# Interleaved tables, an earlier load and a later solve in an eight-core hybrid decoder layer

## The chip, the cores and the metric

The kernel runs on the 8 cores of one Trainium2 chip. Each core computes 128 of the 1024 positions of the output and does not talk to the others. The metric is the device time of the slowest core in microseconds (us), as the median of several executions.

## The reference, cut to what matters

One layer: RMSNorm and a modulation by a conditioning vector, one combined input projection, two token mixers (stick-breaking attention, and a gated DeltaNet), a merge with an output projection, and a gated MLP with a short convolution. All is fp32. The change is in the DeltaNet branch and in what leads to it:

```
shift1, scale1, ... = split(silu(c) @ w_ada + b_ada)
h = modulate(rmsnorm(x, norm1_w), shift1, scale1)          # (1024, 1024)
proj = h @ w_in                                            # q, k, v of both mixers, gates
dn_qkv = silu(causal_dwconv(dn_qkv, dn_conv_w))            # width 4
# per chunk of 64 positions and head (8 heads, key 64, value 128):
decay = where(incl, exp(gcum_i - gcum_j), 0)
L = where(strict, (k beta) k^T * decay, 0)
T = inverse(I + L)
u = T (v beta);  w = T (k beta exp(gcum))
intra = where(incl, q k^T * decay, 0)
for each chunk:
    v_new = u - w state
    o = (q exp(gcum)) state + intra v_new
    state = state * exp(g_last) + (k exp(g_last - gcum))^T v_new
```

Each core runs the recurrence over all positions before its own ones (positions ahead of the sequence are zeros under a mask), and keeps the outputs of its own only.

## The kernel before, in words

Four stages run one behind the other, each a block with a queue of instructions for every engine, written out by hand, and with semaphores between them. A stage ends in a barrier.

`project_a` (to about 175 us) adds up the columns `mod` of the modulation from `w_ada` (VectorE multiplies a 128x1024 piece by a value of `c` and adds it to `acc`; TensorE turns `acc` into columns in `columns`), normalises and scales x, splits it into a high and a low part (`h_hi`, `h_lo`, `hf`), and multiplies nine blocks of `w_in` by it in `product`. A weight block is loaded into `raw`, split by ScalarE (`split`, the high part) and by VectorE or GpSimd (`low`), and multiplied three times (high by high, high by low, low by high). `FIRST` is the order in which the pieces of `w_ada` needed first are loaded; `WARMING` counts matmuls that TensorE runs before and after `columns(SCALE)` and whose result nobody reads. SP's queue loads block 2 behind the mask, two 2 MB pieces of `w_ada` and the constants. The squares of the keys are summed over positions in tiles (`kss_done`), four groups of small matmuls, one behind each of the products 5 to 8.

`prepare` (175 to 439 us) multiplies the other 16 blocks and does all else of the DeltaNet in the gaps. `prepare_order` lists the work: a tick, ("dense", m, q), is three matmuls of 512 columns; 16 blocks of two halves of eight make 256 ticks. Between ticks stand the parts of the decay (`decay`, `gates`, then `diff` and `weights` for each of 8 tiles of 128 positions), the transpositions of 32x32 blocks (`blocks`), the forward substitution of all 128 systems at once on VectorE (`solve` 0 to 30, placed by `solve_events`, which counts VectorE's time at TICK ns a tick), `keys`, `query`, and the merges. Every engine takes its part of each entry in this order. The tables go to DRAM: `keys`, `value`, `solved`, `intra`, `q_dec`. VectorE computes the low half of the next block at the start of the second half of each block (`low`, ticks 40, 56, 72, 88, ...), and TensorE needs it 8 ticks later. `SOLVE_WAIT` is the number of ticks between the last tile and the solve.

`recur` (439 to 593 us) runs the recurrence over 16 chunks, from tables loaded four chunks ahead (`load_t`, T_SLOTS = 4), and between its steps the 28 products of the core's own positions (`own`). TensorE's operands are 128x128 with the two heads of a pair on the diagonal, so a table of 64 rows is loaded in two halves, for r = 0 and 1. Four matmuls (eight records in the profile) make a step: `ps_m` (keys by inverse), `ps_v` twice, `ps_kv`.

`stick` and `tail` are the attention, the merge and the MLP. They are not changed but for the counts that `loaded` gives.

## Time and profile before

| | |
|---|---|
| median of 3 executions | 836.98 us (834.7 to 839.19) |
| the profiled execution | 843.04 us |
| its span, slowest core (core 1) | 841.7 us, mean granted clock 0.887 |
| spans of the eight cores | 822.4 to 841.7 us |
| TensorE busy (matmuls) | 735.7 us, 87% |
| VectorE, ScalarE, GpSimd busy | 398.4, 251.8, 60.5 us |
| DMA | 139.56 MB in 86710 packets |
| packets under 512 B | 34560 |

A matmul of fp32 operands shows as two records. The granted clock is the share of full speed that TensorE was given in a stretch. A wait in brackets is the idle time of the engine ahead of the instruction, with what ended it.

### The profile page before, as it was taken

How to read it: one execution, taken by the hardware profiler on the slowest of the kernel's cores; microseconds unless marked ns; L12 is line 12 of the kernel's file. 1: busy time of each engine (PE TensorE's matmuls, PEld its weight loads, DVE VectorE, ACT ScalarE, POOL GpSimd, SP SyncE). 2: the span in 40 equal slices, each digit the busy share in tenths (PEclk: the TensorE clock that was granted, in tenths of full speed). 3: DMA queues.
4: the chain of work that ended last, by engine and by line, in shares of the span. 5: the costliest groups of instructions: out<-in, count | busy, mean ns of one | idle time of the engine just before them, and what ended most of it. 6: DMA issues, size and time to landing. Idle time of an engine off the chain costs nothing. (4 is left out here: it accounts for less than half of the span.)

```text
span 841.7 us, 11910 instructions; the slowest of 8 cores (822.4 to 841.7 us)
## 1 busy us (share of the span) xinstructions
PE 735.7 (87%) x4754; PEld 638.1 (76%) x4754; DVE 398.4 (47%) x656; ACT 251.8 (30%) x496; POOL 60.5 (7%) x58
## 2 busy tenths in 40 slices
PE   2993998989797799999976799869799998999995
PEld 1792887977576579888856799869246898999994
DVE  1474788432589975254521222213366424754201
ACT  3305433341921212444430012107234202333200
POOL 0001022410000300000012000000133100000000
PEclk9756999679988976899997989979959998999998
DMA  8994177116214510632229999988630296998600
GB/s 218 313 309 149 46 242 234 55 42 149 92 64 150 178 60 25 150 86 66 74 81 230 268 195 200 167 195 330 247 153 1 66 352 248 314 367 275 214 1 26
DMA packets 86710, 139.56 MB, mean 166 GB/s; under 512 B 34560, under 2 KB 59648, under 8 KB 85632
## 3 DMA queue, kind: packets, MB, share of 16 engines
q1 hardware_dynamic: 86368, 137.76, 55.5%
q10 hardware_dynamic: 288, 1.05, 0.4%
q8 instruction: 38, 0.62, 0.3%
q14 instruction: 16, 0.13, 0.1%
HBM read 121.98 MB, written 16.81 MB: 165 GB/s over the span
## 5 line engine op out<-in xcount | busy, mean ns | idle before, releaser
L1060 PE MATMUL prep_ps_s<-h_hi,h_w_hi 128*128 128x512 f32 x256 | 111.0, 434 | 5.0 <-DVE h_w_lo L954 5.0
L1060 PE MATMUL prep_ps_s<-h_lo,h_w_hi 128*128 128x512 f32 x256 | 106.3, 415 | 0.0
L1060 PE MATMUL prep_ps_s<-h_hi,h_w_lo 128*128 128x512 f32 x256 | 105.8, 413 | 0.0
L1915 PE MATMUL tail_ps_b<-tail_h,weights_ring 128*128 128x130 f32 x704 | 83.3, 281 | 2.6 <-DVE tail_h L1869 2.5
L1915 PEld LDWEIGHTS tail_ps_b<-tail_h,weights_ring 128*128 128x128 f32 x704 | 82.0, 195 | 3.9 <-issue 2.5
L1433 PE MATMUL recur_ps_own<-h_own,weights_ring 128*128 128x130 f32 x448 | 61.7, 291 | 8.3 <-DMA weights_ring<-w_tail_dram 8.2
L1060 PEld LDWEIGHTS prep_ps_s<-h_hi,h_w_hi 128*128 128x128 f32 x256 | 51.6, 202 | 18.8 <-DVE h_w_lo L954 5.4
L1433 PEld LDWEIGHTS recur_ps_own<-h_own,weights_ring 128*128 128x128 f32 x448 | 58.1, 206 | 9.0 <-DMA weights_ring<-w_tail_dram 8.7
L904 DVE SCALAR_TENSOR_TENSOR prep_stage<-prep_ps_s,prep_taps,prep_stage 128x511 f32<-128x511 f32 (+2 forms) x48 | 35.9, 749 | 57.9 <-ACT prep_stage L767 29.5
L1060 PEld LDWEIGHTS prep_ps_s<-h_hi,h_w_lo 128*128 128x128 f32 x256 | 51.3, 200 | 12.9
L1060 PEld LDWEIGHTS prep_ps_s<-h_lo,h_w_hi 128*128 128x128 f32 x256 | 51.8, 202 | 10.7
L1876 DVE SCALAR_TENSOR_TENSOR tail_u<-tail_ps_b,tail_taps,tail_u 128x128 f32<-128x128 f32 x88 | 30.6, 350 | 30.8 <-ACT tail_u L1819 29.2
L402 PE MATMUL pa_ps_s<-h_hi,h_w_hi 128*128 128x512 f32 (+1 forms) x96 | 32.8, 396 | 14.2 <-DVE h_lo L333 14.2
L1388 DVE SCALAR_TENSOR_TENSOR recur_state<-recur_state,chunk_decay,recur_ps_kv 128x128 f32<-128x128 f32 x60 | 17.1, 343 | 57.0 <-PE recur_ps_kv L1481 57.0
L1915 PE MATMUL tail_ps_b<-tail_y,weights_ring 128*128 128x128 f32 x352 | 39.6, 275 | 0.0
L1915 PEld LDWEIGHTS tail_ps_b<-tail_y,weights_ring 128*128 128x128 f32 x352 | 39.4, 192 | 0.0
L301 DVE SCALAR_TENSOR_TENSOR pa_acc<-pa_wa,c_act,pa_acc 128x1024 f32<-128x1024 f32 x28 | 37.8, 1350 | 2.6 <-DMA pa_wa<-w_ada_dram 1.6
L1447 PE MATMUL recur_ps_m<-recur_inv,recur_keys 128*128 128x128 f32 x128 | 19.4, 299 | 21.9 <-DMA recur_value<-value_dram 21.9
L1819 ACT ACTIVATE tail_u<-tail_ps_b,tail_taps 128x128 f32<-128x128 f32 x44 | 20.1, 457 | 58.5 <-PE tail_ps_b L1915 58.5
L1447 PEld LDWEIGHTS recur_ps_m<-recur_inv,recur_keys 128*128 128x128 f32 x128 | 17.2, 208 | 23.3 <-issue 23.3
L1616 DVE TENSOR_TENSOR_SCAN stick_rest<-stick_rest 128x1024 f32<-128x1024 f32 (+1 forms) x9 | 24.2, 2695 | 21.5 <-ACT stick_rest L1575 21.5
L402 PEld LDWEIGHTS pa_ps_s<-h_hi,h_w_hi 128*128 128x128 f32 x96 | 20.8, 219 | 17.5 <-issue 14.6
(259 smaller groups left out, 1224.6 us busy)
## 6 DMA issues: line engine op xcount, KB each, us to landing
weights_ring<-w_tail_dram SPq DMA_DIRECT2D x106, 512.0 KB, 8.8
h_raw<-w_in_dram SPq DMA_DIRECT2D x25, 514.0 KB, 5.0
pa_wa<-w_ada_dram SPq DMA_DIRECT2D x6, 2048.0 KB, 10.4
early_spare<-w_ada_dram SPq DMA_DIRECT2D x8, 512.0 KB, 22.0
pa_wa<-w_ada_dram SPq DMA_DIRECT2D x8, 512.0 KB, 20.8
proj_dram<-prep_stage SPq DMA_DIRECT2D x16, 256.0 KB, 4.0
keys_dram<-prep_ring SPq DMA_DIRECT2D x4, 1024.0 KB, 5.2
value_dram<-prep_ring SPq DMA_DIRECT2D x8, 512.0 KB, 3.9
```

The lines of the kernel that those rows point to most:

```text
L301: ins = dve.scalar_tensor_tensor(dst, src, c_k, dst, ALU.mult, ALU.add)
L402: mm = pe.matmul(ps_of(n)[:, cols], w, x[:, cols], start=k == 0 and i == 0, stop=k == KD - 1 and i == 2)
L904: dve.scalar_tensor_tensor(dst, src, tap, dst, ALU.mult, ALU.add).then_inc(conv, 1)
L1060: mm = pe.matmul(ps[half][:], w, h, start=q == 0 and i == 0, stop=q == KD - 1 and i == 2)
L1388: ins = dve.scalar_tensor_tensor(state[:, b], state[:, b], g.chunk_decay[:, n % 2, n // 2, b:b + 1], ps_kv[part][:, i * DV:(i + 1) * DV], ...
L1433: mm = pe.matmul(ps_own[i % 2][:, 0:W], g.ring[:, i % RING_T, k * P:(k + 1) * P], g.h_own[:, k], start=k == 0, stop=k == KD - 1)
L1447: mm = pe.matmul(ps_m[:, b * P:(b + 1) * P], k_beta[:, s, b], inv[:, s, b], start=True, stop=True)
L1616: dve.tensor_tensor_scan(factor, factor, factor, 1.0, ALU.mult, ALU.bypass).then_inc(scan_done, 1)
L1819: act.activation(u[:, i % 4], bank[(UP + i) % BANKS][:, HALO:W], ACT.Identity, scale=taps[:, i, 2:3], bias=taps[:, i, 3:4])\
L1876: dve.scalar_tensor_tensor(u[:, i % 4], bank[(UP + i) % BANKS][:, HALO - back:W - back], taps[:, i, 2 - back:3 - back], u[:, i % 4], ALU.m ...
L1915: mm = pe.matmul(out_of(i, rhs.shape[-1]), g.ring[:, c % RING_T, j * P:(j + 1) * P], rhs[:, n], start=n == 0, stop=n == total - 1)
```

## The change

It has five parts.

1. **Tables in twos.** In the tables that the recurrence reads (`inv`, `keys`, `q_bd`, `intra`) two values that belong together (two neighbouring pairs of heads, or the two factors of a key) now lie side by side, so each run in DRAM is twice as long: 512 B for 256 B, and the values of a half are one run of 2 KB. TensorE reads such a table at every second element. To write them so, the heads of the decay table are ordered otherwise (16 loads instead of 4, `by_parity`, the product of a tile in two instructions per table), and `keys`, `query`, `solve_end` and the merge write interleaved.
2. **Third block.** Its load is issued behind the last piece of `FIRST`, its split stands at k = 4 of ScalarE's scaling loop, and the first 8 warming matmuls are gone.
3. **Keys' norms in rows.** The sums of squares are made as 8 rows of 1024 by matmuls of 512 columns, two groups behind product 5 and two behind product 6; the root is taken in rows, and eight transpositions turn it. `columns` stand behind the products 3, 6 and 8.
4. **Block transpositions.** Those of the first half stand one behind each of tiles 4 to 7; those of the second half follow at once; the four query products become one entry ahead of the solve, and SOLVE_WAIT is 16 instead of 6.
5. **First own weights.** Two blocks of weights are loaded in `prepare` into a buffer of their own (`first_w`), instead of at the start of `recur` by ScalarE's queue.

The core of the diff:

```diff
-    WARMING = (8, 12)
+    WARMING = 12
@@ project_a, SP
             sp.dma_start(first_part(grp, k), d["w_ada"][grp, k // PIECE][:, k % PIECE]).then_inc(ld_first[grp][k], 16)
+        sp.wait_ge(lo_done, 1)
+        sp.dma_start(raw[:, 0], d["w_in"][2]).then_inc(ld[0], 16)
         sp.wait_ge(sum_done, KD)
...
-        for n in range(N):
+        for n in range(1, N):
@@ project_a, ScalarE
-        split(2)
         act.wait_ge(step, 2)
         for k in range(KD + 1):
+            if k == PIECE:
+                split(2)
...
+            if n in (B_Q, B_Q + 1):
+                for b in (2 * (n - B_Q), 2 * (n - B_Q) + 1):
+                    if b >= 2:
+                        act.wait_ge(kss_done, b - 1)
+                    act.activation(sq[:, b % 2], g.x_k[:, b], ACT.Square).then_inc(ksq_done, 1)
+            if n == N - 1:
+                act.wait_ge(kss_done, PAIRS)
+                act.wait_ge(hl_done, KD)
+                act.activation(k_rows, ps_ss[0:HEADS], ACT.Sqrt, bias=g.eps[0:HEADS]).then_inc(kstd_done, 1)
             evacuate(n)
...
+        act.wait_ge(k_turned, 1)
+        act.activation(g.k_std[:], ps_ss[:, 0:TILES * HEADS], ACT.Copy)
@@ project_a, TensorE
-        warm_up(WARMING[0])
         columns(SCALE)
-        warm_up(WARMING[1])
+        warm_up(WARMING)
...
-            if n in (3, 5, 7):
-                columns((n + 1) // 2)
+            if n in (3, 6):
+                columns(n // 3 + 1)
+            if n in (B_Q, B_Q + 1):
+                for b in (2 * (n - B_Q), 2 * (n - B_Q) + 1):
+                    pe.wait_ge(ksq_done, b + 1)
...
+                    for c0 in range(0, S, HALF):
+                        mm = pe.matmul(ps_ss[0:HEADS, c0:c0 + HALF], by_head[:, HEADS - 2 - 2 * b:2 * HEADS - 2 - 2 * b],
+                                       sq[:, b % 2, c0:c0 + HALF], start=b == 0, stop=b == PAIRS - 1)
+                    mm.then_inc(kss_done, 1)
+        columns(4)
+        pe.wait_ge(ld_const, 32)
+        pe.wait_ge(kstd_done, 1)
+        for t in range(TILES):
+            mm = pe.transpose(ps_ss[:, t * HEADS:(t + 1) * HEADS], k_rows[:, t * P:(t + 1) * P],
+                              g.const[0:HEADS, C_IDENT:C_IDENT + HEADS])
+        mm.then_inc(k_turned, 1)
@@ prepare_order
-        if t % (TILES // 2) == TILES // 2 - 1:
-            side("blocks", t // (TILES // 2))
-    side("query", 0)
-    dense(SOLVE_WAIT)
+        if t >= TILES // 2:
+            side("blocks", 0, t - TILES // 2)
+    side("query_decay")
+    for i in range(QUADS):
+        side("blocks", 1, i)
+    side("by_column")
+    dense(QUERY_TICKS)
+    side("query")
+    dense(SOLVE_WAIT - QUERY_TICKS)
+    side("ship_query")
...
-SOLVE_WAIT = 6
+SOLVE_WAIT = 16
@@ prepare, SP
+                    if n == FULL - 3:
+                        for c in range(FIRST_W):
+                            sp.dma_start(g.first_w[:, c], d["w_tail"][c][:, 0:KD * P]).then_inc(g.first_ld[c], 16)
...
-                        sp.dma_start(decay[rows, :, t:t + TILES // 2].rearrange("p h t i -> p h (t i)"),
-                                     src.partition_broadcast(CHUNK)).then_inc(ld_g[t // (TILES // 2)], 16)
+                        for x in range(4):
+                            to = decay[rows, 2 * x:2 * x + 2, t:t + TILES // 2].rearrange("p h t i -> p h (t i)")
+                            src = by_head[x // 2, x % 2].rearrange("d t i -> d (t i)")
+                            sp.dma_start(to, src.partition_broadcast(CHUNK)).then_inc(ld_g[t // (TILES // 2)], 16)
@@ prepare, VectorE
-            pair = of_ring(("keys", b)).rearrange("p (t w h k) -> p t w h k", t=TILES, w=2, h=2)
+            pair = of_ring(("keys", b)).rearrange("p (t h k w) -> p t h k w", t=TILES, w=2, h=2)
...
-                dve.tensor_tensor(tile.rearrange(by_head, r=2), prod((ps_a, ps_b)[t % 2]), tile.rearrange(by_head, r=2), ALU.mult)\
-                   .then_inc(tile_done, 1)
+                dve.tensor_tensor(by_parity(0), prod((ps_a, ps_b)[t % 2], 0), by_parity(0), ALU.mult)
+                dve.tensor_tensor(by_parity(1), prod((ps_a, ps_b)[t % 2], 1), by_parity(1), ALU.mult).then_inc(tile_done, 1)
@@ recur
-    inv, value = (ph.sb(n, [P, T_SLOTS, PAIRS, P]) for n in ("inv", "value"))
-    keys = ph.sb("keys", [P, T_SLOTS, PAIRS, 2, P])
+    inv, value = ph.sb("inv", [P, T_SLOTS, 2, 2, CHUNK, 2]), ph.sb("value", [P, T_SLOTS, PAIRS, P])
+    keys = ph.sb("keys", [P, T_SLOTS, PAIRS, 2, DK, 2])
+    inv_of = [inv[:, :, b // 2, :, :, b % 2].rearrange("p s r i -> p s (r i)") for b in range(PAIRS)]
+    key_of = keys[:].rearrange("p s b r k w -> p s w b (r k)")
...
-        for c in range(FIRST_W):
-            load_chunk(act, g, d, c)
...
-                    mm = pe.matmul(ps_m[:, b * P:(b + 1) * P], k_beta[:, s, b], inv[:, s, b], start=True, stop=True)
+                    mm = pe.matmul(ps_m[:, b * P:(b + 1) * P], key_of[:, s, 0, b], inv_of[b][:, s], start=True, stop=True)
```

## Rows read from the trace of the kernel before

**Rows 1.** Busy time by stretch: PE, PEld, DVE, ACT, POOL; clock, DMA share, GB/s.
```profile
56.00:79.00 23.00, 9.04 (x39) 7.41 (x39) 7.55 (x9) 5.39 (x7) 3.47 (x2) 0.65 0.65 208
79.00:85.00 6.00, 5.79 (x15) 4.58 (x16) 5.73 (x6) 6.00 (x10) 0.00 (x0) 0.54 0.14 56
...
240.00:280.00 40.00, 35.03 (x155) 28.42 (x155) 38.23 (x47) 4.76 (x7) 3.24 (x1) 0.91 0.42 145
...
570.00:580.00 10.00, 10.00 (x92) 10.00 (x92) 4.16 (x13) 7.57 (x13) 0.00 (x0) 1.00 1.02 387
```

**Rows 2.** Who waited for whom, whole span: us in total, times, longest.
```profile
ACT pa_third_hi L208 <- DMA h_raw<-w_in_dram: 39.6, 1, 39.6
...
PE recur_ps_m L1447 <- DMA recur_value<-value_dram: 21.9, 9, 7.9
```

**Rows 3.** Timeline, 56 to 80 us: start, us, engine, line, [idle before].
```profile
56.47 3.76 PE L417 MATMUL pa_ps_s<-h_w_hi 128*128 128x512 f32 x8
...
60.02 2.15 PE L410 MATMUL pa_ps_mod<-const,pa_acc 128*128 128x1 f32 x16
...
62.48 0.17 DVE L356 SCALAR_TENSOR_TENSOR mod<-mod,norms 128x8 f32<-128x8 f32 x1
...
73.03 2.17 ACT L249 ACTIVATE h_x_k<-h_x_k,mod 128x1024 f32<-128x1024 f32 x2
...
79.21 1.19 PE L402 MATMUL pa_ps_s<-h_hi,h_w_hi 128*128 128x512 f32 x2 [14.16 <-DVE h_lo L333]
```

**Rows 4.** Timeline, sums of squares of x, and keys' norms with their root.
```profile
15.03 16.29 PE L423 MATMUL pa_ps_ss<-pa_sq,const 128*128 128x512 f32 x32 [15.03 <-ACT pa_sq L240]
...
146.83 3.58 PE L451 MATMUL pa_ps_ss<-const,pa_sq 128*128 128x2 f32 x16 [2.62 <-ACT pa_sq L261]
...
162.35 2.92 PE L451 MATMUL pa_ps_ss<-const,pa_sq 128*128 128x2 f32 x16
...
170.27 1.84 PE L451 MATMUL pa_ps_ss<-const,pa_sq 128*128 128x2 f32 x16
...
174.28 0.32 ACT L264 ACTIVATE k_std<-pa_ps_ss,eps 128x64 f32<-128x64 f32 x1
```

**Rows 5.** Timeline, 192 to 212 us: SP's loads of the decay table.
```profile
192.93 3.69 SPq L719 DMA_DIRECT2D prep_decay<-gcum_dram  x4
...
210.73 0.60 ACT L771 ACTIVATE prep_stage<-prep_ps_s 128x512 f32<-128x512 f32 x1 [9.46 <-DMA proj_dram<-prep_stage]
```

**Rows 6.** Timeline, 223 to 253 us: tiles and block transpositions.
```profile
223.81 8.37 DVE L1018 STREAM_TRANSPOSE prep_final<-prep_decay 32x1024 f32<-32x1024 f32 x4
...
232.96 1.13 PE L1147 MATMUL prep_ps_side<-h_x_k 64*64 64x64 f32 x32 [5.54 <-DVE prep_decay L998]
...
242.06 8.72 DVE L1018 STREAM_TRANSPOSE prep_final<-prep_decay 32x1024 f32<-32x1024 f32 x4
...
250.81 2.29 DVE L1021 TENSOR_TENSOR prep_final<-prep_final,prep_by_sys 128x2048 f32<-128x2048 f32 x1
```

**Rows 7.** Timeline, 261 to 294 us: the solve. TensorE at tick 80 and tick 108.
```profile
262.78 0.79 PE L1060 MATMUL prep_ps_s<-h_hi,h_w_hi 128*128 128x512 f32 x1 [4.97 <-DVE h_w_lo L954]
...
292.93 1.22 PE L1106 MATMUL prep_ps_side<-prep_eg_row,const 8*128 8x256 f32 x2 [4.91 <-DVE prep_q_dec L981]
```

**Rows 8.** Timeline, 442 to 560 us: the recurrence, eight records a step.
```profile
442.87 0.62 SPq L1289 DMA_DIRECT2D recur_inv<-solved_dram  x1
...
444.09 6.58 PE L1433 MATMUL recur_ps_own<-h_own,weights_ring 128*128 128x130 f32 x32 [8.22 <-DMA weights_ring<-w_tail_dram]
...
451.93 1.13 PE L1447 MATMUL recur_ps_m<-recur_inv,recur_keys 128*128 128x128 f32 x8 [1.26 <-DMA recur_value<-value_dram]
...
512.04 1.06 PE L1447 MATMUL recur_ps_m<-recur_inv,recur_keys 128*128 128x128 f32 x8
...
559.66 2.05 PE L1447 MATMUL recur_ps_m<-recur_inv,recur_keys 128*128 128x128 f32 x8 [7.87 <-DMA recur_value<-value_dram]
```

**Rows 9.** DMA of the stretch 440 to 560 us: packets; queue, packets, MB, share.
```profile
DMA packets 39280, 24.69 MB, mean 206 GB/s; under 512 B 28189, under 2 KB 35869, under 8 KB 39270
...
q1 hardware_dynamic: 38982, 23.51, 95.0%
q10 hardware_dynamic: 288, 1.05, 2.7%
```

More of the change, by code:

```diff
@@ L723, in _ @@
                                  d["gcum"][c].rearrange("(h t) i -> h t i", h=HEADS)[:, KEPT:TILES]).then_inc(ld_eg, 16)
-            elif kind == "query" and index[0] == PAIRS:
-                sp.wait_ge(q_step, PAIRS)
+            elif kind == "ship_query":
+                sp.wait_ge(q_step, 1)
                 sp.dma_start(d["q_dec"], q_dec[:]).then_inc(st_q, 16)
@@ L735, in _ @@
                     for b in range(2):
-                        sp.dma_start(d["solved"][q, own[b]], lt_final[rows, b]).then_inc(st_s, 16)
+                        sp.dma_start(d["solved"][q, own[b]], lt_final[rows, b].rearrange("p t x i d -> p t x (i d)")).then_inc(st_s, 16)
         store_unit(len(UNITS) - 1)
@@ L818, in _ @@
                 act.activation(q_std[:], ps_qss, ACT.Sqrt, scale=float(DK), bias=eps_q[:]).then_inc(qstd_done, 1)
-            elif kind == "query" and index[0] == 0:
+            elif kind == "query_decay":
                 act.wait_ge(ld_eg, 32)
@@ L977, in _ @@
                 keys(*index)
-            elif kind == "query" and index[0]:
-                b = index[0] - 1
-                dve.wait_ge(bc_done, b + 1)
-                then(dve.tensor_tensor(q_dec[:, b], g.q_x[:, b], ps_a[:, 0:QW], ALU.mult), q_step)
+            elif kind == "query":
+                dve.wait_ge(bc_done, 1)
+                for c in range(2):
+                    pairs = slice(2 * c, 2 * c + 2)
+                    ins = dve.tensor_tensor(q_dec[:, :, c].rearrange("p n i d -> p d n i"),
+                                            g.q_x[:, pairs].rearrange("p d (n i) -> p d n i", i=CHUNK),
+                                            ps_a[:, c * HALF:(c + 1) * HALF].rearrange("p (d n i) -> p d n i", d=2, i=CHUNK), ALU.mult)
+                then(ins, q_step)
             elif kind == "weights":
@@ L1100, in _ @@
                 mm.then_inc(kt_done, 1)
-            elif kind == "query" and index[0]:
-                b = index[0] - 1
-                pe.wait_ge(*((q_step, b) if b else (tile_done, TILES)))
+            elif kind == "query":
+                pe.wait_ge(tile_done, TILES)
                 pe.wait_ge(a_step, 10)
-                pe.matmul(ps_a[:, 0:QW], g.const[0:HEADS, C_SEL + b * P:C_SEL + (b + 1) * P], eg_row[:],
-                          start=True, stop=True).then_inc(bc_done, 1)
+                for b in range(PAIRS):
+                    mm = pe.matmul(ps_a[:, b * QW:(b + 1) * QW], g.const[0:HEADS, C_SEL + b * P:C_SEL + (b + 1) * P], eg_row[:],
+                                   start=True, stop=True)
+                mm.then_inc(bc_done, 1)
             elif kind == "merge":
                 if index[0] == 0:
-                    pe.wait_ge(q_step, PAIRS)
+                    pe.wait_ge(q_step, 1)
                     pe.wait_ge(cross_done, QUADS)
@@ L1268, in recur @@
     m_no = {key: n for n, key in enumerate([s for s in ORDER if s[0] in ("w", "out")])}
-    solved = d["solved"].rearrange("q j (t b r) i -> q t r j b i", t=TILES // 2, r=2)
+    KEPT_CHUNK = WANTED - KEPT * (P // CHUNK)
     def off_diagonals(s):
-        wide = keys[:].rearrange("p s b w k -> p s (b w) k")
-        return [table[halves[r], s, :, halves[1 - r]] for table in (inv, wide) for r in range(2)]
+        return [part for r in range(2) for part in (inv[halves[r], s, :, 1 - r], keys[halves[r], s, :, 1 - r])]
     def freed(key):
@@ L1368, in _ @@
                 for r in range(2):
-                    clear(table[halves[r], i, :, halves[1 - r]])
+                    clear(table[halves[r], i, :, 1 - r])
     @block.vector
@@ L1455, in _ @@
                 for b in (2 * part, 2 * part + 1):
-                    pe.matmul(ps_v[part][:, side_of(b)], inv[:, s, b], value[:, s, b], start=b % 2 == 0, stop=False,
+                    pe.matmul(ps_v[part][:, side_of(b)], inv_of[b][:, s], value[:, s, b], start=b % 2 == 0, stop=False,
                               skip_group_check=True)
@@ L1480, in _ @@
                 for b in (2 * part, 2 * part + 1):
-                    mm = pe.matmul(ps_kv[part][:, side_of(b)], k_rest[:, n % T_SLOTS, b], v_new[:, b], start=True, stop=True)
+                    mm = pe.matmul(ps_kv[part][:, side_of(b)], key_of[:, n % T_SLOTS, 1, b], v_new[:, b], start=True, stop=True)
                 mm.then_inc(kv_done, 1)
@@ L1486, in _ @@
                 for b in range(PAIRS):
[L1487 removed]
+                    mm = pe.matmul(ps_o[:, b * DV:(b + 1) * DV], intra_of[b][:, n - WANTED], v_new[:, b], start=False, stop=True,
                                    skip_group_check=True)
@@ L2000, in build @@
         own.close()
+        first_sems.close()
 def constants():
```

167 lines of the change are left out of this document (87 added, 80 removed).

## The prediction, made before the changed kernel was run

> **What bounds the kernel now.** I read the profile in this order: the busy time by stretch, then who waited for whom, then the timeline around each long wait, then the DMA packets. The kernel runs four stages one behind the other. In the last one (after 640 us) TensorE simply works, so a microsecond that TensorE loses earlier stays lost, and one it wins earlier stays won. So the question for each edit is only whether TensorE stands still there. It does at four places.
>
> First, the start. The columns of `mod` are ready at 62.65 us, yet ScalarE scales its first block at 73.03, because its queue stands in `split(2)` on a load of `raw` (39.6 us of waiting), and TensorE starts its first product at 79.21 after 14.16 us of nothing [rows 2, 3]. In the stretch around it TensorE is busy 9 of 23 us, and for the 6 us behind it the granted clock is 0.54, half of full, so about its lower level of 1.2 GHz [rows 1].
> Second, the tiles of the decay table: four block transpositions in a row hold VectorE for 8.37 us, and TensorE waits 5.54 us for the tile behind them [rows 6].
> Third, the solve: VectorE is late with a lower half of weights (TensorE waits 4.97 us) and with a query product (4.91 us) [rows 7].
> Fourth, the recurrence: TensorE waits 21.9 us in nine waits for the tables of a chunk [rows 2], and 8.22 us for its first weights [rows 8]. The DMA queues are full there: 98% of 16 engines over 120 us, moving 24.69 MB in 39280 packets, of which 28189 are under 512 B [rows 9].
>
> **Third block's load and split.** The load of block 2 is now issued behind the last piece of `FIRST`, ahead of the mask and of the two 2 MB pieces, and the split stands at k = 4 of the scaling loop. The 8 warming matmuls ahead of `columns(SCALE)` go too. They ran from 56.47 for 3.76 us and the columns came at 60.02 behind them [rows 3], although the last part of the accumulator was done at about 56.1 (VectorE's timeline). So the columns start at about 56.4, last the same 2.15 us, and VectorE, which still normalises until 58.6, has `mod` at about 59.0 instead of 62.65: 3.6 us. ScalarE then starts at once, not at 73.03: another 10.4 us. Together 14.0 us. What hides the moved split (1.06 us): ScalarE works 2.5 us a block (1.1 + 1.05 + 0.3) against TensorE's 2.8 (12 matmuls at 0.23), and block 2 is not multiplied for 20 us. Queued behind the split are the scalings of blocks 4 to 7, so the load must land by 69; issued at 35 in a queue that took 22 us, it lands near 57. The mask lands some 1.7 us later than now (514 KB at about 300 GB/s), near 58, and is wanted at 60. With a gap of some 2 to 4 us instead of 14 before the first product, part of the half-clock stretch may go as well: 0 to 2.3 us, I take 1. **Term: 15** (11 to 17).
>
> **Keys' norms in rows.** 64 matmul records in four groups of about 1.84 us at full clock (2.92 to 3.58 when slow, [rows 4]) become 8 matmuls of 512 columns; 16 matmuls of that kind took 16.29 us in the opening stage with their waits for squares [rows 4], 0.85 each where they follow at once, so 1.7 a pair: nothing gained in work. Two groups come together now, so TensorE stands on ScalarE's squares once more or less as it did (2.62 us, [rows 4]); the `columns` between them stand elsewhere, which would uncover that 1.8 us more. At the end, the table load of 1.28 and the root (0.32, on the path at 174.28, [rows 4]) move under the last product, and a copy of about 0.3 and eight small transpositions take their place. I take 1.5 gained, from -3 to +5. **Term: 1.5.**
>
> **Decay table in twos.** The heads' order makes 16 loads of the 4 on SP's queue, 128 KB each. The 4 took 3.69 us to issue [rows 5]; 16 at 0.62 each (the issue of a 64 KB load, [rows 8]) take 10, at 0.92 each (3.69/4) 15. So the `raw` load and the stores queued behind them go out 6 to 11 us later. Who waits: ScalarE, whose next evacuation stood 9.46 us on such a store until 210.73 [rows 5]. But that store was issued at 199.5 to 200.9 and lay behind the 2 MB in the rings; issued at 205 to 209, with the 2 MB mostly moved, it lands about 3 us later, at 208 to 212. **Term: 0** (from -6 to +2).
> The Trainium skill (DMA: Bandwidth & Descriptors, Measured) asks to batch DMAs and counts about 2 us fixed for each. If those were paid in a row, 12 more DMAs would cost 24 us; the issue row of 0.62 us with its neighbours in flight speaks against it.
>
> **Block transpositions.** Half of them (four of 2.1 us) now stand one behind each of tiles 4 to 7. A tile takes TensorE 2.9 us; VectorE then has 0.9 (the tile's product in two halves, 0.69 now) + 2.1 = 3.0, and for tile 6 with the masked product 4.6. So TensorE's wait of 5.54 us falls to about 0.5 at tile 7, and the 5 us at half speed behind it (a matmul of 512 columns follows the one before after 0.43 us there, after 0.23 at full clock) go: 5 + 2 us.
>
> **The solve.** It starts 10 ticks later (SOLVE_WAIT 16 for 6). From tick 80 to tick 108 TensorE took 292.93 - 4.91 - 262.78 = 25.2 us, 0.9 us a tick [rows 7]. Between tick 58 and the first solve step VectorE had 8.72 (transpositions) + 2.29 (scaling by column) = 11 us of work for 5.4 us of ticks [rows 6], so it came in 5.6 us late, and there was no slack to make it up: those are the waits of 4.97 and 4.91 us. Now it has 2.1 + 8.7 + 2.3 + 1.4 (all query products, once) = 14.5 for 16 ticks = 14.4 plus TensorE's own four query matmuls (2.5). It comes in 0 to 3 us late. The lower half that was late at tick 80 is now ahead of the solve in VectorE's queue. VectorE stays full, so I leave 4 of the 9.9 us of waits standing, which saves 5.9, and count 5, since low halves at ticks 88 and 104 meet a fuller queue. The planner's end moves from tick 120 to 147 and the store of the solved blocks to 166 of 256, so nothing waits for them. **Term for transpositions and solve: 7 + 5 = 12** (3 to 20).
>
> **First own weights.** They arrive in the stage before. TensorE may start at the barrier, about 439.2, not at 444.09. But its next need, the tables of chunk 0, is issued by SP only from 442.87 (it clears semaphores until then), six loads of about 0.65 us, and they are used at 451.93 now [rows 8]. With fewer packets and no weights in the queues they land at about 450. What was a wait for weights becomes a wait for tables. **Term: 2** (0 to 5).
>
> **Tables in twos.** For a chunk there are now 256 + 512 packets of 512 B and 128 of 2 KB in place of 1536 of 256 B and 512 of 512 B. Price of a packet: the 3401 packets of 4 KB in the 120 us (39270 - 35869) at 387 GB/s for a share of 1.02 [rows 1, 9] take 0.173 us each on an engine, 588 us; the queues' 98.3% of 1920 engine-us leave 1299 for 35869 small packets, 36 ns each. Before: 2048 x 0.036 + 160 x 0.173 (1.25 weight blocks a chunk) = 101 engine-us, 6.3 us a chunk. After, if 512 B cost 36 ns as well: 28 + 11 + 28 = 67, 4.2 us; if they cost double: 94, 5.9 us. TensorE's own pace from chunk 0 to 14 is (559.66 - 451.93 - 20.6 of waits - 9 at half clock) / 14 = 5.6 us. SP's queue is next: 6 + 1.25 issues of 0.62 make 4.5 us a chunk, and the last chunks' tables (8 loads for 12) 5 us once. So DMA falls below TensorE's pace and the 20.6 us of waits behind chunk 0 fall to 2 to 4 (chunk 1 is still wanted about 1.5 us before it lands). After each of the three long waits TensorE runs at half speed, as at 559.66 (2.05 us for eight, against 1.06) [rows 8]; over three to four such groups that is 3 us each. 17 + 5 of these 9. **Term: 22** (8 to 29).
> No row shows TensorE reading every second element. Nearest are the rows of contiguous reads: eight in 1.06 us. Below nothing it cannot cost; above, at half speed, 32 reads a chunk x 0.12 us x 16 chunks = 61 us and 6 more for the last chunks. I take 0, being nearest to what is read now: both values of a pair stay neighbours. The Trainium skill (SBUF — State Buffer, the note on cachelines behind the port map) says that two hits in a 16-byte line already give full bandwidth, which a step of two fp32 meets; by it the cost is 0, but no row here shows it. VectorE's interleaved writes (`keys`, 1.22 us each now) I take as unchanged too.
>
> **Sum.** 15 + 1.5 + 0 + 12 + 2 + 22 = 52.5 us. The profiled execution took 843.0 us as a whole (span 841.7 and 1.3 around it), 6.1 over the median of 836.98. 843.0 - 52.5 = 790.5 for an execution like it, and 6.1 less, 784.5, at the median: **785 us**.
>
> **Rivals.**
> A. The bound stays with the packets: 512 B cost nearly double, a chunk takes 5.9 us. For it: 36 ns is a mean over both sizes, and I cannot part them. The 22 become 8: **799 us**. Chance 0.15.
> B. VectorE or ScalarE gives nothing back in the second stage: the longer SP queue pushes the store and the decay work by 5 us, and the late solve's lower halves, now competing with convolutions from tick 122, take the places of the waits removed. For it: VectorE is busy 38 of 40 us there [rows 1]. Term 12 becomes 0 and 5 more are lost: **802 us**. Chance 0.13.
> C. Reading in steps of two slows TensorE. In place of 0, up to 67 us; it decides from 52 us, that is from reads about 1.8 times as long. Against it: the pairs lie together. At half speed: **851 us**, slower. Chance 0.06 (0.05 beyond the bound, the rest about no change).
> D. Everything comes, the clock too: 17 + 3 + 17 + 3 + 28 = 68: **769 us**. Chance 0.13.
> The forecast itself: 0.53.
>
> **Numbers.** Range: the forecast and A, B and most of D: 768 to 810, which leaves out C and the ends of B and D, some 2 in 10; the forecast's own range is 775 to 795. A measurement of this kernel tells 0.5%, 4 us, from no change. Faster 0.93, same 0.02, slower 0.05.
>
> **What would show it.** In the changed profile: ScalarE's wait for `raw` ahead of `third_hi` gone and the first product at 64 to 67 us; no wait over 1.5 us at the tiles; waits on `h_w_lo` of together under 5 us; the recurrence's eight records of `ps_m` still 1.06 us, packets under 512 B almost gone, waits for tables under 5 us behind chunk 0. I am wrong if these eight records take over 1.5 us, if TensorE's first product is still behind 70 us, or if the wait at chunk 0 grows by what the first weights gave.

## The result, and the profile after

Beside the kernel before (837.7 us, median of four) the changed kernel took 808.5 and 810.8 us: ratio 0.967 [0.962, 0.972], 28 us gained where 52.5 were predicted. On a second chip it took 804 us, ratio 0.961 [0.955, 0.966], 33 us. So it is faster, and by little more than half of what the sum said. Executions in which some cores ran at a lower granted clock are left out of times and ratios; the profiled one of the changed kernel is such (cores 6 and 7 took 202 us for their last stage, the others 177), so rows below are of its core 1 (span 794.3) unless another is named.

First the lengths of the stages, from the rows that open them on each core, as means over eight cores, in us. "Start" ends at the first scaled block, "first" at ScalarE's squares of q, "second" at the clearing of `state`, "recurrence" at the first row of the stage behind it.

```
kernel                      start  first  second  recurrence
before                       73.2   97.9   261.5   151.3
changed, first chip          61.3   95.1   257.6   139.4
changed, second chip         59.9   95.0   255.4   139.8
```

The two stages behind these take 71 and 177 us in all three. As the mean of the two chips the four stretches shrank by 32 us: 15.5 in start and first stage together (16.5 predicted), 5 in the second stage (12 predicted), 11.7 in the recurrence (24 predicted). So what is missing is missing in two places.

Who waited for whom in the changed kernel, whole span (us in total, times, longest), the answer to [rows 2] and to the waits of [rows 6, 7]:

```profile
PE recur_ps_m L1497 <- DMA recur_value<-value_dram: 11.7, 3, 6.0
PE prep_ps_side L1191 <- DVE prep_decay L1040: 5.2, 2, 2.7
PE pa_ps_ss L466 <- ACT pa_sq L266: 4.3, 1, 4.3
PE recur_ps_own L1483 <- PEq L96: 3.2, 1, 3.2
...
PE prep_ps_s L1103 <- DVE prep_taps L991: 2.4, 1, 2.4
...
PE prep_ps_s L1103 <- ACT prep_stage L804: 2.2, 1, 2.2
PE prep_ps_side L1166 <- DVE prep_tab L1074: 2.0, 1, 2.0
```

The list has new names. The waits of 5.0 us (a lower half of weights) and 4.9 us (a query product) are gone, and a wait of 2.0 us for a table of the solve stands there instead. At the tiles 2.7 + 2.5 us are left, where the kernel before had 5.5 + 2.2. New are 2.4 us for taps, which is a lower half once more (VectorE copies the taps of a block right behind its lower half, and signals both together), and 2.2 us for a bank (of the memory that TensorE writes to) that ScalarE had not emptied.

The start, answer to [rows 1, 3]: two windows (same columns), then rows of the timeline.

```profile
60.00:66.00 6.00, 5.42 (x15) 3.96 (x15) 4.63 (x7) 5.34 (x6) 0.00 (x0) 0.65 0.93 298
66.00:80.00 14.00, 13.22 (x58) 10.32 (x57) 13.31 (x11) 12.54 (x18) 3.97 (x2) 1.00 0.34 108
```

```profile
60.04 0.17 DVE L373 SCALAR_TENSOR_TENSOR mod<-mod,norms 128x8 f32<-128x8 f32 x1
...
60.24 2.19 ACT L254 ACTIVATE h_x_k<-h_x_k,mod 128x1024 f32<-128x1024 f32 x2 [27.77 <-DVE mod L373]
...
65.31 0.70 PE L419 MATMUL pa_ps_s<-h_hi,h_w_hi 128*128 128x512 f32 x2 [0.58 <-DVE h_lo L350]
```

ScalarE now waits for `mod`, not for `raw`, and starts 0.03 us behind it. The first product stands at 65.31, not 79.21, after a gap of 0.58 us, and right behind it (66 to 80 us) the granted clock is 1.00, where it was 0.54 in the 6 us behind the first product before.

The recurrence, answer to [rows 8], SP's and TensorE's rows in order of time.

```profile
409.45 5.23 PE L1483 MATMUL recur_ps_own<-h_own,first_w 128*128 128x130 f32 x32 [3.22 <-PEq L96]
...
419.87 2.05 PE L1497 MATMUL recur_ps_m<-recur_inv,recur_keys 128*128 128x128 f32 x8 [5.20 <-DMA recur_value<-value_dram]
...
439.35 1.18 PE L1497 MATMUL recur_ps_m<-recur_inv,recur_keys 128*128 128x128 f32 x8 [0.48 <-DMA recur_value<-value_dram]
...
452.03 2.05 PE L1497 MATMUL recur_ps_m<-recur_inv,recur_keys 128*128 128x128 f32 x8 [6.04 <-DMA recur_value<-value_dram]
...
457.06 1.11 PE L1506 MATMUL recur_ps_v<-recur_value,recur_inv 128*128 128x128 f32 x8
...
459.79 1.11 PE L1497 MATMUL recur_ps_m<-recur_inv,recur_keys 128*128 128x128 f32 x8
```

```profile
412.99 0.62 SPq L1340 DMA_DIRECT2D recur_inv<-solved_dram  x1
...
431.52 2.46 SPq L1230 DMA_DIRECT2D weights_ring<-w_tail_dram  x5
...
438.81 3.32 SPq L1343 DMA_DIRECT2D recur_value<-value_dram  x1
```

All three waits for tables stand ahead of 453 us: chunk 0, 3 and 4; behind chunk 4 there is none on this core. Chunk 4's tables, the first that wait for a free slot, are issued behind the tables of four chunks and 11 weight blocks (twos behind chunks 0, 1 and 2, then five in a row), and the last of them takes SP 3.32 us to issue. The queues are full by then; the windows of busy time say so, in DMA's share before the last number:

```profile
425.00:435.00 10.00, 9.92 (x82) 9.75 (x82) 2.82 (x8) 1.75 (x4) 0.00 (x0) 0.95 1.07 284
435.00:445.00 10.00, 9.52 (x83) 9.36 (x83) 3.10 (x10) 1.16 (x3) 0.00 (x0) 1.00 1.07 324
445.00:455.00 10.00, 3.96 (x23) 3.79 (x23) 0.85 (x2) 0.60 (x1) 0.00 (x0) 0.75 1.11 224
...
465.00:475.00 10.00, 10.00 (x90) 10.00 (x89) 3.59 (x11) 1.75 (x4) 0.00 (x0) 1.00 1.03 215
```

A full share alone doesn't make TensorE wait: from 465 to 475 us it is 1.03 and TensorE is busy throughout. So what delays chunk 4 has to be looked for in when its tables went out and in what stood ahead of them.

Core 3 still has eight waits, 17.7 us, and a recurrence of 148.4: the slowest core sets the time. So here are the waits for tables by chunk, as means over eight cores, in us:

```
                                  chunk 0    1-4    5-13   14-15
before                              2.4      9.7     2.7     5.3
before, one weight block            2.3      3.3     2.6     5.8
changed (first chip)                5.8      7.8     0.3     0.2
changed, one weight block           4.9      1.1     0.6     0.0
```

("One weight block" are two of the experiments below.) The wait at chunk 14, gone now, was no matter of a steady rate. In the kernel before SP issues 12 loads of `q_bd` and `intra` in a row ahead of chunk 14's tables, and in that stretch DMA's share is only 0.72:

```profile
540.31 0.68 SPq L1306 DMA_DIRECT2D recur_q_bd<-q_dec_dram  x1
...
547.75 0.60 SPq L1308 DMA_DIRECT2D recur_intra<-intra_dram  x1
...
549.02 0.58 SPq L1289 DMA_DIRECT2D recur_inv<-solved_dram  x1
```

```profile
540.00:560.00 20.00, 12.13 (x107) 11.97 (x106) 3.95 (x12) 2.04 (x5) 0.00 (x0) 0.89 0.72 160
```

The changed kernel issues 8 such loads, in 5.1 us (496.8 to 501.9) instead of 8.1, and issues them further ahead of their use. Which of the two took the wait away was not tried apart.

The DMA of the later stretch, 455 to 535 us, changed kernel, answer to [rows 9]:

```profile
DMA packets 15083, 20.60 MB, mean 258 GB/s; under 512 B 1478, under 2 KB 10569, under 8 KB 15075
...
q1 hardware_dynamic: 15075, 20.49, 97.1%
```

By the prediction's own formula: 97.1% of 1280 engine-us is 1243; 4506 packets of 2 KB or more at 0.173 are 780, which leaves 463 for 10569, 44 ns each. If a packet of 2 KB takes half of a 4 KB one, it is 55 ns. The same formula gave 36 ns for the mixture before, most of it 256 B. So by this estimate 512 B cost 1.2 to 1.5 times as much as that mean: between the forecast (36) and rival A (72). A chunk then costs DMA 5.1 to 5.2 us, an estimate too, still under TensorE's pace, which is 5.96 us here (chunks 5 to 13 of core 1).

### The profile page after: what moved, and what is told of

It is laid out like the page before. It is cut to its first block and busy times, and to the rows that moved or that the text cites. A ratio compares the mean times of both kernels' runs of the same rounds, so it can differ in the third digit from the quotient of the medians.

```text
span 825.0 us, 11846 instructions; the slowest of 8 cores (794.3 to 825.0 us)
## 1 busy us (share of the span) xinstructions
PE 745.2 (90%) x4706; PEld 643.1 (78%) x4706; DVE 396.9 (48%) x664; ACT 255.2 (31%) x499; POOL 61.1 (7%) x61
## 5 line engine op out<-in xcount | busy, mean ns | idle before, releaser
L1965 PE MATMUL tail_ps_b<-tail_h,weights_ring 128*128 128x130 f32 x704 | 97.9, 313 | 2.4 <-DVE tail_h L1919 2.3
L1965 PEld LDWEIGHTS tail_ps_b<-tail_h,weights_ring 128*128 128x128 f32 x704 | 96.5, 226 | 3.8 <-issue 2.5
L1483 PE MATMUL recur_ps_own<-h_own,weights_ring 128*128 128x130 f32 x416 | 54.3, 280 | 0.1
L1483 PEld LDWEIGHTS recur_ps_own<-h_own,weights_ring 128*128 128x128 f32 x416 | 51.2, 196 | 0.2 <-issue 0.2
L1965 PE MATMUL tail_ps_b<-tail_y,weights_ring 128*128 128x128 f32 x352 | 43.4, 291 | 0.0
L1965 PEld LDWEIGHTS tail_ps_b<-tail_y,weights_ring 128*128 128x128 f32 x352 | 43.3, 208 | 0.0
L318 DVE SCALAR_TENSOR_TENSOR pa_acc<-pa_wa,c_act,pa_acc 128x1024 f32<-128x1024 f32 x28 | 35.8, 1280 | 3.5 <-DMA pa_wa<-w_ada_dram 2.4
L1431 DVE COPY recur_v_new<-recur_ps_v 128x256 f32<-128x256 f32 x32 | 13.6, 425 | 45.0 <-PE recur_ps_v L1514 44.7
L804 ACT ACTIVATE prep_stage<-prep_ps_s 128x512 f32<-128x512 f32 x16 | 9.5, 595 | 71.8 <-DMA proj_dram<-prep_stage 37.9
L419 PE MATMUL pa_ps_s<-h_hi,h_w_hi 128*128 128x512 f32 (+1 forms) x96 | 29.7, 363 | 2.0 <-DVE h_lo L350 2.0
```

The source lines that it names most:

```text
L318: ins = dve.scalar_tensor_tensor(dst, src, c_k, dst, ALU.mult, ALU.add)
L419: mm = pe.matmul(ps_of(n)[:, cols], w, x[:, cols], start=k == 0 and i == 0, stop=k == KD - 1 and i == 2)
L1431: dve.tensor_copy(v_new[:, pairs], ps_v[part][:, 0:2 * DV].rearrange("p (b v) -> p b v", b=2)).then_inc(vn_done, 1)
L1483: mm = pe.matmul(ps_own[i % 2][:, 0:W], weights_of[:, k * P:(k + 1) * P], g.h_own[:, k], start=k == 0, stop=k == KD - 1)
L1965: mm = pe.matmul(out_of(i, rhs.shape[-1]), g.ring[:, c % RING_T, j * P:(j + 1) * P], rhs[:, n], start=n == 0, stop=n == total - 1)
```

## The experiments

Each kernel was compared with the kernel before on its own chip; stage lengths are means over the eight cores of one profiled execution. How far such a length can be trusted shows in kernels that have a stage as the changed kernel has it: the recurrence took 138.0 to 140.9 us in seven of them, the second stage 254.4 to 257.9 us in ten. Four runs (small packets, contiguous reading, one weight and ScalarE's tables) were made on a chip on which the kernel before took 863 us, as the last stage alone took some 20 us more; of these only ratios and the lengths of earlier stages are used.

**The changed kernel again (control).**

> The changed kernel itself, unchanged, beside the others on this chip. Both theories: 0.967 of the kernel before, as in the first comparison.

Ratio 0.961 [0.955, 0.966]: somewhat better than expected; the intervals of the two measurements overlap.

**The start undone.**

```
-        sp.wait_ge(lo_done, 1); sp.dma_start(raw[:, 0], d["w_in"][2])   # behind FIRST
+        (in the loop behind the pieces, as before); split(2) ahead of the scaling loop; WARMING = (8, 12)
```

> The changed kernel with the third block's load, its split and the 8 warming matmuls put back where they were. My theory: the edit gives what the stages show, 12 us at the first scaled block and up to 2 behind it, so this kernel takes about 822 to 825 us where the changed one takes about 810, and its first block is scaled at 73 us instead of 61. Rival: what the start wins is given back in the second stage (its work comes earlier but waits for the same stores), so this kernel is less than 6 us slower than the changed one.

822 us, ratio 0.983 [0.978, 0.988]. First block scaled at 74.4, start and first stage 171.6 us against 155.7, second stage 256.5 as in the changed kernel: 16 us, nothing of them given back. The rival fell. The load, the split and the warming matmuls were put back together, so their shares are not known.

**The first own weights undone.**

```
+        for c in range(FIRST_W): load_chunk(act, g, d, c)      # in the recurrence, by ScalarE
```

> The changed kernel with the first two own weights loaded by ScalarE at the start of the recurrence again, 1 MB more in the queues ahead of the first tables. My theory: the recurrence begins with full queues, so the 1 MB costs its transfer time (about 3.5 us at 300 GB/s) and the wait for the first tables grows by about that: 3 to 5 us slower, about 814. Rival, as the prediction had it: the wait only changes its name from weights to tables, 0 to 2 us, not to be told from the changed kernel.

809 us, ratio 0.966 [0.962, 0.970], recurrence 141.1 against 139.6: 1.5 us, the rival's size and not mine, though hardly more than the spread of such lengths. As means over eight cores TensorE waited 8.7 us for weights and 10.9 for tables, against 0.4 and 14.1 in the changed kernel, which waits 3.2 us more for the stage to begin (`PEq L96`; here that lies inside the wait for weights). So 19.6 stand against 17.7: the wait mostly changed its name.

**Norms undone.**

```
-  8 matmuls of 512 columns into 8 rows, root in rows, 8 transpositions
+  64 matmuls of 2 columns in four groups, root in columns
```

> The changed kernel with the keys' norms by 64 small matmuls in four groups again. The stages show nothing of the predicted 1.5 us: I expect the stretch from the first scaled block to the end of the first stage to be 95 to 97 us as in the changed kernel. Rival, the prediction's size: 96.5 to 97, with the changed kernel at 95.

First stage 97.2 us against 95.0 with the edit on the same chip (the run with one weight again); ratio 0.965 [0.962, 0.968]. The rival, the prediction's size, held: about 2 us.

**The order of the second stage undone**, with 16 loads, and with 4 loads.

```
-        if t >= TILES // 2: side("blocks", 0, t - TILES // 2)      SOLVE_WAIT = 16
+        if t % 4 == 3: four blocks in a row                        SOLVE_WAIT = 6
```

> The changed kernel with the block transpositions four in a row behind tiles 3 and 7 again and the solve 6 ticks behind the tiles; the query product stays one event. My theory: the second stage gives back the 5 to 6 us by which it became shorter, the wait of TensorE for a tile is 5 us again: about 815. Rival, the prediction's size: 12 us, about 822. Second rival: the stage has other limits (stores, granted clock) and the order is worth nothing.

> The changed kernel with the decay table loaded by 4 DMAs of 512 KB instead of 16 of 128 KB. The heads then lie in the old order, so decay factors meet the wrong heads; the amount of work is the same. My theory: the 12 more issues hold back a store that ScalarE waits 12.4 us for and TensorE behind it 2 to 4 us, so 4 loads make the kernel 2 to 4 us faster, about 807. Rival, as the prediction had it: the store lands with the 2 MB in either case and nothing changes (within 1 us).

> The changed kernel with the order of the second stage put back (transpositions in fours, solve 6 ticks behind the tiles) and the decay table in 4 loads; heads lie in the old order. It tells whether the two costs add. Theory 1: the 16 loads cost 5 us of the second stage in either order, so this stage takes 258.5 us, as in the changed kernel, and the order alone is worth 10 us, near the 12 predicted. Theory 2: behind the old order the late store is covered by VectorE's lateness and 4 loads give nothing: 263 us.

The second stage of the four kernels:

```
                 16 loads   4 loads
new order         256.5      252.7
old order         263.4      260.8
```

The order is worth 7 to 8 us (12 predicted), the 12 further loads cost 2.6 to 3.8 (0 predicted). Neither theory of the last expectation was exact: the costs mostly add. The old order took 815.7 us with 16 loads, a single time without an interval, and 809 us with 4 loads, ratio 0.967 [0.961, 0.974]; the new order with 4 loads took 804 us, ratio 0.960 [0.954, 0.966]. The mechanism, rows of the changed kernel on SP, ScalarE and TensorE:

```profile
173.41 10.73 SPq L753 DMA_DIRECT2D prep_decay<-gcum_dram  x16
...
194.17 0.60 ACT L804 ACTIVATE prep_stage<-prep_ps_s 128x512 f32<-128x512 f32 x1 [12.41 <-DMA proj_dram<-prep_stage]
...
194.82 0.50 PE L1103 MATMUL prep_ps_s<-h_hi,h_w_hi 128*128 128x512 f32 x1 [2.23 <-ACT prep_stage L804]
```

and of the kernel with 4 loads:

```profile
173.50 4.06 SPq L750 DMA_DIRECT2D prep_decay<-gcum_dram  x4
...
191.64 0.60 ACT L802 ACTIVATE prep_stage<-prep_ps_s 128x512 f32<-128x512 f32 x1 [9.79 <-DMA proj_dram<-prep_stage]
```

SP is held 6.7 us longer, the store behind it lands 2.5 us later (both stretches start at the same time), and TensorE waits 2.23 us for the bank that ScalarE then empties late. As a mean over eight cores this wait is 1.7 to 3.2 us in each of the 11 kernels that issue the 16 loads in a row, and at most 0.1 us in the five that don't (4 loads in either order, and the three kernels with later loads below). Waits with the old order and 16 loads (core 4):

```profile
PE prep_ps_side L1190 <- DVE prep_decay L1039: 6.4, 2, 4.3
PE prep_ps_s L1102 <- DVE h_w_lo L988: 5.1, 1, 5.1
PE prep_ps_side L1165 <- DVE prep_tab L1073: 4.6, 1, 4.6
PE prep_ps_s L1102 <- ACT prep_stage L803: 3.8, 1, 3.8
```

**Small packets, reading in twos.**

```
-  value loads: 128 rows of 2 KB a chunk
+  src = d["value"][halves[c], t].rearrange("j (y z w) -> j y z w", z=2, w=CHUNK)[:, :, r]   # 1024 pieces of 256 B
```

> The changed kernel, but the value tables are read in 1024 pieces of 256 B a chunk in place of 128 of 2 KB (every second piece of a row, so the values are permuted); bytes and DMAs are the same. This gives the recurrence 1792 small packets a chunk, near the 2048 of before. If a small packet costs 36 ns, as predicted, a chunk takes 32 engine-us more, 2 us, DMA is above TensorE's 5.6 us a chunk again, and the stage gets 15 to 25 us longer. My theory from the traces: the tables in twos gave about 13 us in the recurrence with their small packets, so this gives back 8 to 14 us. Rival: packets did not matter, only the start-up burst: under 4 us.

Ratio 0.976 [0.970, 0.981], recurrence 142.7 against 139.6 of the changed kernel on other chips: 3 us, under what I expected and inside the rival's bound. It didn't settle the price, as the start-up can cover it; the same edit without the start-up's burst is below.

The tables read contiguously. The products are then made of the wrong elements, so the copy of `ps_m` is multiplied by 0 to keep values small: this kernel leaves out the right result, and one operand of the second of the two `ps_v` groups is zeros.

```
-  key_of, inv_of: every second element                 w_neg = ps_m * -1.0
+  key_of, inv_of: contiguous                           w_neg = ps_m * 0.0
```

> The changed kernel, but the recurrence reads its tables inv and keys contiguously instead of every second element, so its products are made of the wrong elements; the copy of ps_m is scaled by 0 so that values stay small. My theory: eight records take 1.05 us again instead of 1.11, three groups of eight a chunk, 16 chunks: 2 to 3 us faster. Rival, as predicted: reading in twos costs nothing (within 0.5 us). Second rival: the longer reads are hidden behind waits for tables, so nothing is seen in the time though the records are shorter.

Recurrence 138.0 against 139.6, inside the spread; a single time, 830.6 us, no interval. By itself inconclusive; it is repeated below without the burst.

**One weight block behind each of the first tables, and ScalarE's queue.**

```
-            for c in range(FIRST_W + 2 * n, FIRST_W + 2 * n + 2): load_chunk(sp, g, d, c)      AHEAD_W = FIRST_W + 2 * T_SLOTS
+            load_chunk(sp, g, d, FIRST_W + n)                                                 AHEAD_W = FIRST_W + T_SLOTS
```

> The changed kernel with one weight block of 512 KB behind each of the first four chunks' tables instead of two: 2 MB less in the queues of the first 20 us, weights loaded 4 fewer ahead. My theory: the waits of 11 to 18 us for tables that are left are the start-up burst of 2.6 MB of tables and 4 MB of weights with full queues; chunk 1 to 4 land 2 to 7 us sooner and the kernel is 4 to 8 us faster, about 804. Rival: the weights are then late for TensorE, or the queues stay full for the whole stage, and nothing is won.

> The changed kernel with one weight block behind each of the first four chunks' tables, again, as the control of the others on this chip: recurrence 130 us, total some 8 us under the changed kernel, ratio to before 0.955.

Ratios 0.960 [0.953, 0.967] and, on the other chip, 0.954 [0.950, 0.959]; recurrence 130.3 and 130.1 us: 9.4 us shorter. Rows of the second of them, TensorE's and one of SP's (the last load of chunk 4):

```profile
412.36 5.41 PE L1482 MATMUL recur_ps_own<-h_own,first_w 128*128 128x130 f32 x32 [3.21 <-PEq L96]
...
423.75 2.04 PE L1496 MATMUL recur_ps_m<-recur_inv,recur_keys 128*128 128x128 f32 x8 [5.97 <-DMA recur_value<-value_dram]
...
448.95 1.18 PE L1496 MATMUL recur_ps_m<-recur_inv,recur_keys 128*128 128x128 f32 x8 [0.39 <-DMA recur_value<-value_dram]
```

```profile
438.25 0.62 SPq L1343 DMA_DIRECT2D recur_value<-value_dram  x1
```

Chunk 0 is as late as ever; chunk 4 waits 0.39 us instead of 6.04, and runs its first eight records in 1.18 us instead of 2.05. SP has issued its last load 22.9 us behind chunk 0's first one, against 29.1 in the changed kernel. The table of waits above has the means: 7.8 us at chunks 1 to 4 become 1.1. The four blocks took both room in the queues and places in SP's order; the edit removes both, and the two were not tried apart.

```
+        tables(act, 0)      # chunk 0's six loads by ScalarE, not by SP
```

> The changed kernel with the six loads of chunk 0's tables issued by ScalarE, which stands free at the start of the recurrence, and not by SP, which issues the first only 3.5 us after the stage begins. My theory: the tables of chunk 0 land 3 us sooner, of TensorE's wait of 5.5 us for them 2.5 is left: 2 to 4 us faster. Rival: the transfer of the first tables competes with the others and the landing doesn't move, or ScalarE is held by the same thing as SP: within 1 us.

Recurrence 135.4 against 139.6; a single time, 829.9 us. The mechanism that I named fell. ScalarE's and SP's queues and TensorE, core 1:

```profile
413.96 0.65 ACTq L1335 DMA_DIRECT2D recur_inv<-solved_dram  x1
...
417.39 0.62 ACTq L1338 DMA_DIRECT2D recur_value<-value_dram  x1
```

```profile
417.53 0.82 SPq L1230 DMA_DIRECT2D weights_ring<-w_tail_dram  x2
```

```profile
414.00 5.33 PE L1488 MATMUL recur_ps_own<-h_own,first_w 128*128 128x130 f32 x32 [3.22 <-PEq L96]
...
424.80 2.04 PE L1502 MATMUL recur_ps_m<-recur_inv,recur_keys 128*128 128x128 f32 x8 [5.47 <-DMA recur_value<-value_dram]
```

The loads go out 3.6 us sooner than SP's would, but chunk 0's product stands 10.8 us behind the first own one, against 10.4 in the changed kernel. Now 6.8 us pass from the last issue to the product instead of 3.0, while SP's weights go out beside them. That the weights are what slows them was not tried apart. What the stage won, it won ahead of chunk 5: the waits at chunks 1 to 4 are 5.1 us as a mean over eight cores, not 7.8, and the wait at chunk 0 is 5.7, as before (5.8).

**Is the burst all of it?** The kernel before, with one weight behind each of the first tables:

> The kernel before with one weight block behind each of the first four chunks' tables. Theory 1 (burst and packets are two separate causes): a chunk still costs DMA more than TensorE's 6 us, so the stage keeps most waits and gets 3 to 5 us shorter, 147. Theory 2 (the burst was all of it): 151 falls to about 138 or below and the tables in twos are worth little by themselves.

Ratio 0.987 [0.983, 0.992]. With it the recurrence makes a square:

```
                           two weights   one weight
kernel before                 151.3        142.4
changed kernel                139.6        130.1
```

Tables in twos and first weights are worth 12 us in either column, the burst 9 in either row: two separate causes, theory 1, though I had expected 3 to 5 us of the burst and 9 came.

**Without the burst: later decay loads, small packets, contiguous reading.**

```
+    side("gates", 1)      # the second 8 of 16 decay loads, 14 ticks after the first 8
```

> The changed kernel with one weight block behind each of the first four chunks' tables, and the second half of the 16 decay loads issued 14 ticks later, behind the raw load and two stores. It computes the reference. My theory: the recurrence gets 8 us shorter as in the run with one weight, the second stage 3 to 5 us, because the store that ScalarE waits for goes out 5 us sooner: 798 where the changed kernel takes 810, a ratio to before of 0.953. Rival: the late half of the decay table comes too late for tile 4 and the second stage gains nothing: 802 to 803.

794.5 us, ratio 0.951 [0.945, 0.956]: second stage 252.0, recurrence 131.9. It beats both kernels, the one before by 4.9%, about 41 us. The second stage is as short as with 4 loads (252.7), so the 16 loads themselves did not hurt, only the place of the last 8 ahead of a store.

> The kernel with one weight and later decay loads, its value tables read in 1024 pieces of 256 B a chunk in place of 128 of 2 KB (values permuted). At the 36 ns a small packet of the prediction this is 2 us of DMA a chunk more, 6.3 against TensorE's 6.0: 0.3 x 14 = 4 us and the start-up's share, 2 to 3: the recurrence takes 137 to 139 instead of 131. Rival: packets cost less than 36 ns here: 131 to 133. Second rival: they cost more, 150.

Ratio 0.957 [0.953, 0.960], recurrence 136.7 against 131.9 and 130.1: 5 to 6.6 us for 896 more small packets a chunk, just under the 137 to 139 expected. Bytes and DMAs are the same, so packets do have a price here.

> The kernel with one weight and later decay loads, reading inv and keys contiguously (products of the wrong elements, ps_m's copy scaled by 0). With fewer waits to hide it, 0.05 us a group of eight, three groups a chunk, 16 chunks should show in the length of the recurrence: 2.3 us shorter than the kernel it is made from. Rival: waits for tables take it up and the stage is as long.

Ratio 0.947 [0.941, 0.953] against 0.951, recurrence 129.5 against 131.9, 2.4 us. But the two runs with one weight read in twos and took 130.1 and 130.3, so neither ratio nor stage settles it. The rows do (here of the contiguous kernel; the changed kernel's stand above with 1.11):

```profile
495.17 1.06 PE L1499 MATMUL recur_ps_m<-recur_inv,recur_keys 128*128 128x128 f32 x8
...
497.85 1.06 PE L1508 MATMUL recur_ps_v<-recur_value,recur_inv 128*128 128x128 f32 x8
```

The zeros are no operand of these groups, and in the changed kernel itself a group whose two operands lie contiguously takes 1.05 us.

```profile
501.07 1.05 PE L1514 MATMUL recur_ps_v<-recur_state,recur_w_neg 128*128 128x128 f32 x8
```

The pace says the same. On the core that waits least, chunks 5 to 13 take 5.96 us each in the changed kernel and in the one with one weight, and 5.81 in both kernels that read contiguously, as in the kernel before with one weight block: 0.15 us a chunk, for three groups of eight.

## Why the prediction was right or wrong, point by point

**Third block, 15 us: right.** `mod` came at 60.04 (59.0 predicted), ScalarE at once, the first product at 65.31 (64 to 67 predicted), full clock behind it. Undoing it cost 16 us over both stretches. (With the norms' 2.2 that is more than the 15.5 that both stretches lost together: with the start undone they take 171.6 us, the kernel before 171.1, so the norms' edit wins nothing there.)

**Norms, 1.5: right in size**, 2.2 measured; the row of the root in columns, on the path before, is now under the last product.

**First own weights, 2: right in mechanism, and in size as far as 1.5 us can be told.** The wait for weights did become one for tables: at chunk 0 it grew from 2.4 to 5.8 us (5.2 on core 1). The prediction's last sentence calls it wrong if this wait grows by what the first weights gave, and it nearly did: of 7.7 us of waiting for weights 0.4 are left and 3.2 are now waited for the stage's begin, so about 4 went and 3.4 came at chunk 0.

**Tables in twos, 22: wrong, the largest miss.** Together with the first weights 24 were predicted and 11.7 came. What failed is the step "So DMA falls below TensorE's pace and the 20.6 us of waits behind chunk 0 fall to 2 to 4". It treats all of these waits as the cost of a steady chunk. As means over eight cores the kernel before waited 17.7 us behind chunk 0, and only 2.7 of them at chunks 5 to 13, the steady part; 9.7 stood at chunks 1 to 4 and 5.3 at chunk 14. The edit took away those of the steady part and of chunk 14 almost wholly (0.5 us left of 8.0), so there the step held. At chunks 1 to 4 it left 7.8 of 9.7: the stage begins with the tables of four chunks and 11 weight blocks ahead of chunk 4's tables, and that is the same before and after. With four of these blocks held back 9 us more came, in either kernel, and reading in twos costs 2.4. 11.7 + 9.4 + 2.4 = 23.5, near the 24; that it comes so close is partly chance, as each length is known to 1 to 2 us. The price of 36 ns was too low for 512 B as well, as rival A said, but by the estimate above a chunk stayed below TensorE's pace, so this cost little except on cores such as 3. TensorE's pace, 5.6 us in the working, was 5.8 with contiguous reads.

**Reading in twos, 0: wrong in size.** 0.05 us for each eight records, three such groups a chunk (24 records, where the prediction's bound counted 32), 2.4 us in all. The rule that the prediction took from the Trainium skill (SBUF — State Buffer, the note on cachelines behind the port map), full bandwidth at two hits in a 16-byte line, would have made it 0; the records say 5% for this pattern. Rival C, at half speed, is excluded.

**Transpositions and solve, 12: wrong in size, the mechanism right.** The order gave 7 to 8. Two reliefs were too large. On core 1 the long wait at a tile fell from 5.5 to 2.5 us, not to 0.5. And of the 9.9 us in the solve 4 were to be left standing for a VectorE that stays full; as means over eight cores, on the two chips, 6.4 and 8.7 are: lower halves 2.9 and 4.1 (with the one that bears the taps' name), a table of the solve 2.1 and 2.2, a bank that VectorE had not emptied 1.4 and 2.4. The last is new (none before), from the convolutions of which rival B spoke.

**Decay loads, 0: wrong in size, inside its stated bounds.** 2.6 to 3.8 us lost. The step "it lands about 3 us later" was near (2.5); what it left out is that ScalarE's lateness reaches TensorE, which waits about 2 to 3 us for it. Rival B named this chain, the longer queue that pushes the store, at 5 us.

## What to carry to other kernels

A rate argument for a steady loop says nothing of the loop's first turns: count what is issued ahead of the first slot that has to be waited for, and ask whether it fits into the time until it is wanted. Read a sum of waits by chunk before giving it one cause: here a total of 20.6 us was three things, a start, a steady part and an end. Twelve more DMAs cost 3 to 4 us where a store stood behind them and nothing that can be seen where the later eight went out behind the store, so place them, rather than count them. And when a wait is removed from an engine that stays full, look up who is next in its queue, and don't count the whole gain (here 7 to 8 us of 12 came).

## What the runs showed of the hardware

TensorE's products with a stationary side read every second fp32 took 1.11 us for eight records where contiguous ones took 1.06; with both sides read so (`ps_m`) they took 1.11 too. Loads moved to a second engine's queue went out 3.6 us earlier and were no sooner in place, with 1 MB of weights issued on the first queue from the last of them on. Splitting the value tables' 2 KB rows into 256 B pieces (896 more small packets a chunk) cost 5 to 6.6 us over 16 chunks, less than half a microsecond each.
